# Splitting a 32-row projection into four column groups of the PE array, with a fold matmul one job later

## The diff under test

The 24 matmuls of job 12 write four column groups: chunk k goes to PSUM partitions 32 (k mod 4) and up, so that the full bank holds four partial sums. VectorE scales them into an SBUF tile V_PART (128 x 512, fp32) at the place in its order where it wrote the values before. Behind the first query job PE waits for that, and one fp32 matmul with `fold` adds the four groups into bank 3. VectorE then waits for this matmul and copies the 32 rows to V, ahead of the scale "wsc" of the pooling weights. The order of everything else is unchanged, and the semaphore a_hi, which nothing used, is dropped.

```diff
+        V_PART = w32(48400, 512)
...
+        vs_part, vs_mm = sem("vs_part"), bias_col
...
-        ORDER += [("p", V0, 0), ("wsq", 1, 0), ("wsq", 1, 1), ("n", late[1], 0), ("n", late[2], 0), ("e", V0, 0), ("p", Q0, 0)]
+        ORDER += [("p", V0, 0), ("wsq", 1, 0), ("wsq", 1, 1), ("n", late[1], 0), ("n", late[2], 0), ("e", V0, 0), ("p", Q0, 0), ("vs", 0, 0)]
         ORDER += [("wsc", 1, 0), ("whi", 1, 0), ("wlo", 1, 0), ("whi", 1, 1), ("wlo", 1, 1), ("n", late[3], 0)]
...
-                    v.tensor_scalar(V[0:TS, NT, :], bank[0:TS, :], fac[0:TS, 5:6], None, ALU.mult).then_inc(vals_out, 1)
+                    v.tensor_scalar(V_PART, bank, fac[:, 5:6], None, ALU.mult).then_inc(vs_part, 1)
+
+            def sample_values():
+
+                v.wait_ge(vs_mm, 3)
+                v.tensor_copy(V[0:TS, NT, :], ps[0:TS, 3, :]).then_inc(vals_out, 1)
...
+                elif what == "vs":
+                    sample_values()
...
                     mm.then_inc(proj_mm, 1)
+                    if p == Q0:
+                        pe.wait_ge(vs_part, 1)
+                        pe.matmul(ps[0:TS, 3, :], fold[:, :], V_PART, start=True, stop=True).then_inc(vs_mm, 1)
                     return
...
+                if (kind, b) == ("v", 0):
+                    for half in range(2):
+                        for wh, xh in TERMS:
+                            for q in range(4):
+                                k = 4 * half + q
+                                mm = pe.matmul(ps[TS * q:TS * (q + 1), bank, :], smp_hl[:, k, xh, :], WVHL[:, wh, k, :],
+                                               start=(half == 0 and (wh, xh) == TERMS[0]),
+                                               stop=(half == 1 and (wh, xh) == TERMS[-1]))
+                    mm.then_inc(proj_mm, 1)
+                    return
...
-                        elif b:
+                        else:
                             mm = pe.matmul(ps[:, bank, :], h[:, k, xh, cols], WVHL[:, wh, k, :], **se)
-                        else:
-                            mm = pe.matmul(ps[0:TS, bank, :], h[:, k, xh, :], WVHL[:, wh, k, :], **se)
```

More of the change, by code:

```diff
@@ L241, in encoder_step @@
         v_wlo, hist_set = sem("v_wlo"), sem("hist_set")
-        a_aggr, a_rstd, a_xhat, a_tr, a_full, a_hi, a_lo = (
-            sem("a_aggr"), sem("a_rstd"), sem("a_xhat"), sem("a_tr"), sem("a_full"), sem("a_hi"), sem("a_lo"))
+        vs_part, vs_mm = sem("vs_part"), bias_col
+        a_aggr, a_rstd, a_xhat, a_tr, a_full, a_lo = (
+            sem("a_aggr"), sem("a_rstd"), sem("a_xhat"), sem("a_tr"), sem("a_full"), sem("a_lo"))
         smp_hi, smp_lo = sem("smp_hi"), sem("smp_lo")
```

## What the kernel has to compute

```python
D_MODEL, SEQ, DEC_SEQ, PAST_LEN, SB_HEADS, SB_HEAD_DIM = 1024, 2048, 32, 512, 8, 64

def token_mixers(h, w_in_l, w_pool_l, pool_scale_l, hist):
    proj = h @ w_in_l                      # [u | q | k | v], 512 columns each
    u = proj[..., :POOL_WIDTH]
    ...
    v = proj[..., o + 2 * SB_WIDTH:o + 3 * SB_WIDTH].reshape(b, t, SB_HEADS, SB_HEAD_DIM)
    ...
    sb = stick_breaking_sample(q, jnp.concatenate([cache_k_l, k], axis=1),
                               jnp.concatenate([cache_v_l, v], axis=1), cache_k_l.shape[1])
```

## The kernel as it stood

| | before |
|---|---|
| time, median of two runs | 615.9 us (615.7 to 616.1) |
| profiled execution, its own time | 616.39 us |
| its span, slowest core (core 0) | 614.6 us |
| spans of the eight cores | 608.2 to 614.6 us |
| PE busy | 560.2 us (91%) |
| VectorE busy | 388.2 us (63%) |
| ScalarE busy | 313.7 us (51%) |
| mean DMA rate | 161 GB/s |
| granted TensorE clock, mean of core 0 | 0.989 |
| PE idle ahead of matmuls on w_ada, all in all | 15.0 us |

### One profiled run, no edit

The page is one execution under the profiler, slowest core; times in us unless marked ns, Lnnn a source line. Parts: engine busy times, 40 slices in busy tenths (PEclk is TensorE's granted clock), DMA queues, the critical chain, the costliest instruction groups (busy, mean ns, idle before and its releaser), DMA issues.

```text
span 614.6 us, 11747 instructions; the slowest of 8 cores (608.2 to 614.6 us)
## 1 busy us (share of the span) xinstructions
PE 560.2 (91%) x4908; PEld 370.3 (60%) x4913; DVE 388.2 (63%) x706; ACT 313.7 (51%) x415; POOL 123.9 (20%) x178
## 2 busy tenths in 40 slices
PE   0889989799999999999899999998999998999993
PEld 0444447564454454444466565567888876988893
DVE  4375566524674334226788887885777689566666
ACT  0184575541231222140468673457879897287841
POOL 2000100000000101300376664111222232610002
PEclk9999999999999999999999999999999998999997
DMA  7998611437465858330720520438756541525201
GB/s 230 330 339 264 216 53 51 139 119 259 144 206 206 285 206 237 136 128 11 264 81 1 207 70 1 138 124 298 268 194 203 202 159 49 174 111 189 96 2 70
DMA packets 21117, 99.24 MB, mean 161 GB/s; under 512 B 3072, under 2 KB 4160, under 8 KB 13512
## 3 DMA queue, kind: packets, MB, share of 16 engines
q1 hardware_dynamic: 21064, 98.48, 47.1%
HBM read 88.27 MB, written 10.21 MB: 160 GB/s over the span
## 4 chain that ended last, share of the span: by engine, by line
PE 44%; DVE 13%; ACT 10%; issue 4%; DMA 3%; POOL 2%; DVEq 0%; POOLq 0%; ACTq 0%
PE ps L1842 10%; PE ps L1840 7%; PE ps L2296 7%; ACT work L958 5%; DVE work L1466 4%; PE ps L2260 3%; PE ps L2087 3%; PE ps L2171 3%; PE ps L1761 2%; PE ps L2074 2%; PE ps L2061 2%; ACT work L948 2%; DMA work<-w_gu 1%; PE ps L1789 1%; DMA work<-w_ada 1%
## 5 line engine op out<-in xcount | busy, mean ns | idle before, releaser
L2260 PE MATMUL ps<-work 128*128 128x260 f16 (+2 forms) x1296 | 121.9, 255 | 2.4 <-DVE work L1486 2.4
L2260 PEld LDWEIGHTS ps<-work 128*128 128x128 f16 x1296 | 106.1, 98 | 15.9 <-DVE work L1486 3.4
L1842 PE MATMUL ps<-work 128*128 128x512 f16 x384 | 87.6, 384 | 0.2 <-ACT work L802 0.2
L1840 PE MATMUL ps<-work 128*128 128x512 f16 x384 | 86.1, 379 | 1.7 <-DVE work L1266 1.6
L1466 DVE SCALAR_TENSOR_TENSOR work<-work,scl 128x2048 f16<-128x2048 f32 x22 | 55.9, 2543 | 19.3 <-ACT work L958 19.3
L1842 PEld LDWEIGHTS ps<-work 128*128 128x128 f16 x384 | 37.5, 99 | 43.7 <-issue 1.9
L1840 PEld LDWEIGHTS ps<-work 128*128 128x128 f16 x384 | 36.4, 98 | 45.0 <-DVE work L1283 2.4
L2296 PE MATMUL ps<-work 128*128 128x132 f16 (+2 forms) x792 | 62.1, 238 | 1.0 <-DVE work L1642 0.5
L2296 PEld LDWEIGHTS ps<-work 128*128 128x128 f16 x792 | 55.7, 97 | 5.9 <-DVE work L1642 1.0
L662 POOL TENSOR_TENSOR stat<-stat,small 128x1 f32<-128x1 f32 (+2 forms) x25 | 4.7, 189 | 225.2 <-DVE stat L1104 225.2
L958 ACT ACTIVATE work<-work,scl 128x2048 f16<-128x2048 f32 x22 | 43.9, 1997 | 9.9 <-DVE inv L1460 9.9
(11 more groups left out here) (267 smaller groups left out, 841.1 us busy)
## 6 DMA issues: line engine op xcount, KB each, us to landing
work<-w_ada SPq DMA_DIRECT2D x24, 1024.0 KB, 7.1
work<-w_gu SPq DMA_DIRECT2D x22, 1024.0 KB, 5.4
work<-w_down SPq DMA_DIRECT2D x8, 1408.0 KB, 9.6
work<-x_all SPq DMA_DIRECT2D x16, 512.0 KB, 7.3
work<-w_in SPq DMA_DIRECT2D x2, 2048.0 KB, 23.0
kt_out<-work SPq DMA_DIRECT2D x4, 1024.0 KB, 7.9
v_out<-work SPq DMA_DIRECT2D x4, 1024.0 KB, 11.2
work<-w_o SPq DMA_DIRECT2D x1, 4096.0 KB, 15.6
```

What stands on the lines that cost most here:

```text
L1840: mm = pe.matmul(ps[:, bank, 0:BLK if b else TS], WKHL[:, wh, i, k, :], h[:, k, xh, :], **se)
L1842: mm = pe.matmul(ps[:, bank, :], h[:, k, xh, cols], WVHL[:, wh, k, :], **se)
L2260: mm = pe.matmul(ps[:, 2 * (u % 3) + w, cols], ghl(j)[:, wh, w, k, :], H2[:, k, xh, cols], start=(k == 0 and (wh, xh) == (0, 0)), stop=(k ...
```

## Expected

PE was taken to bound the kernel where the change acts. The second query job's delay of 6.1 us less 3.6 us absorbed by later waits left 2.5 us: 615.9 + 2.5 = 618.4 us, range 616.0 to 620.6.

## On the chip

Change in run time: +4.9%.

| | before | after |
|---|---|---|
| time, median | 616.1 us | 645.3 us |
| ratio after to before | | 1.049 (95% interval 1.0473 to 1.0506) |
| profiled execution, its own time | 616.39 us | 644.37 us |
| spans of the eight cores | 608.2 to 614.6 us | 612.2 to 642.7 us |

The kernel became 4.9% slower, 29.2 us, where 618.4 us was forecast.

What follows compares the result with a forecast made beforehand.

Steps and rivals of the forecast that it cites:

- The shorter job: Sample rows' value job: its 24 matmuls take 1.4 us instead of 5.4; first query job moves from 100.42 to 98.3 us.
- The wait of PE for the scaled sums: Behind the first query job: PE stands from about 102 to 108.1 us, until VectorE has written V_PART.
- The fold matmul: Behind the first query job: the added fp32 matmul with 512 columns costs about 1.1 us.
- The start of the second query job: After wait and fold, the second query job starts near 109.2 us instead of 103.2, 6 us late.
- What comes back: Ahead of pooling jobs and first transposes: earlier PE waits of 1.8, 0.4 and 1.4 us absorb 3.6 us of the delay.
- The net delay: Whole kernel: 6.1 us of delay less 3.6 us absorbed leaves 2.5 us, with no slack seen behind it.
- strongest way to a time that isn't slower: VectorE's eviction comes early enough that the fold waits for nothing; kernel keeps 4.0 - 1.1 = 2.9 us, for 613.0 us.
- a time past 628 us: Whole kernel: much slower would take a whole further missed load; slower by over 2% was given chance 0.02.

## Looking back

### Why the prediction was wrong

**The step that failed.** The prediction found the pause, and took it for lost time only: PE would stand from about 102 to 108 us for the scaled partial sums, later waits would give most of it back, and 2.5 us would stay. It put nothing in its sum for what PE's clock does during and after such a pause. That was the main cause of the outcome, some 28 of the 29.2 us. In the changed kernel PE stood 5.22 us, the granted clock fell to 0.50, came back to full within some 5 us of work, and at about 116 us went to 0.81 on three of the four pairs of cores (on 41 of 48 pairs over all executions counted), where it stayed until about 278 us. Between two cores of the same execution, one with and one without the stretch at 0.81, the same matmuls started 26.2 us apart at its end.

**What shows it.** With 24 added matmuls in the pause, and every wait left as it was, the changed kernel took 617.1 us instead of 645.3. The kernel before, given a pause of 4.88 us and nothing else, took 644.25 us as a median of six executions, of which one took 617.3 us. With VectorE's scaling moved ahead of its two norm tiles the pause went away and the time was 616.7 us; with the fold two query jobs later it was 617.1 us. With the job in one column group as before, and pause and fold left, it was 646.5 us. So the loss needs the pause, the pause alone brings it in most executions, and no part of the column groups in it is seen.

**The terms of the sum.**

- The shorter job: forecast 1.4 us instead of 5.4, measured 1.5. The first query job moved up by about 2 us, as forecast, since it waits for VectorE's part of the own rows. Right.
- The wait of PE for the scaled sums: forecast 6 us, measured 1.48 us for the norm matmul ahead of it and 5.22 us after it. Right in size.
- The fold matmul: forecast 1.1 us. It takes 1.05 us at full clock, but 1.91 us where it ran, behind the pause.
- The start of the second query job: forecast 109.2 instead of 103.2, which is 6.0 us (the sum went on with 6.1). With the pause filled it came 5.9 us late. Right.
- What comes back: forecast 3.6 us, from 1.8, 0.4 and 1.4 us of waits ahead of the pooling jobs and the transposes. From the start of the sample job to the transposes behind the pooling jobs PE took 36.8 us before (95.13 to 131.93) and 38.6 us (95.09 to 133.73) with the pause filled. So of 5.9 us 1.8 were left and 4.1 came back: these waits went, and matmuls in a row overlap where a wait had parted them. The net delay is 1.8 us against a forecast of 2.5; the whole kernel was 0.23% slower in that run (1.4 us).
- The clock at 0.50: on a core of the changed kernel that did not go to 0.81 the same way took 40.9 us (95.32 to 136.19), 2.2 us more than with the pause filled. Missing from the forecast.
- The clock at 0.81: the remaining 26 us (645.3 less 617.1 and 2.2). Missing from the forecast.

**The other side.** The prediction also named its strongest way to a time that isn't slower: if the fold waited for nothing, the kernel would keep 4.0 us of the shorter job less 1.1 us for the fold, for 613.0 us. With the scaling moved early that condition was met, and the kernel took 616.7 us, 0.13% more than the kernel before. The shorter job set 4.0 us free, but PE then stood 1.75 us ahead of the first query job and 1.48 us ahead of the small norm matmul behind it. That matmul needs squares from ScalarE which came no sooner than before, and the prediction had no such wait. With the fold on top, the second query job started 0.6 us later than before (8.65 against 8.02 us behind the start of the sample job), and PE waited 1.76 us for ScalarE ahead of the pooling jobs as before. The forecast that a time past 628 us would take a whole further missed load was wrong too; a wait of 5 us was enough.

**Was it to be read before?** Half of it. The clock's fall to 0.50 was in the trace of before: on core 0, PE was busy for 0.51 us in 86 to 88 us, and 90 to 92 us show 0.50.

```profile
86.00:88.00 2.00, 0.51 (x3) 0.31 (x3) 2.00 (x2) 2.00 (x6) 0.00 (x0) 1.00 0.00 0
...
90.00:92.00 2.00, 2.00 (x6) 0.73 (x5) 1.15 (x2) 1.12 (x3) 0.00 (x0) 0.50 0.91 340
```

The Trainium skill, page "TensorE: Matmul & The Clock Gate", section "HAM oscillation — how this bites in real kernels", describes waits between bursts of matmuls after which the burst starts at the low clock. The traces agree, with 0.50 behind the pause. With the stretch at 0.50 alone the changed kernel would have lost 2.2 us more, not 28. No stretch at 0.81 followed the dip in the trace of before (the mean clock of its cores was 0.989 to 0.994), so that trace did not show it.

**What stays open.** Why the clock goes to 0.81 after the restart, on some pairs of cores and not on others, no run shows. The changed kernel had 41 of 48 pairs at a mean clock of 0.94, the pause alone 5 of 20, and the pause with the shortened job but no fold 8 of 32; with the fold and the job in one column group it was 25 of 28. Something that comes with the fold makes more pairs fall, and it wasn't settled whether it is the fp32 matmul, or VectorE and ScalarE, which were 2.3 to 2.7 us later because VectorE waited for it and then copied. It hardly matters to the time, since one fallen pair sets it.

### What to carry to other kernels

A wait that is put into a PE that was working without gaps is not priced by its length: look at the granted clock of every core behind it, and weigh a dependency by how long PE stands. Put the consumer behind PE work that needs nothing from the producer, or let the producer go first on its own engine; here a move of one entry or of one line changed 645 to 617 us. And ask of shortened work what the engine will wait for next: here two waits of 1.75 and 1.48 us took most of the 4.0 us that the shorter job set free, and the fold took the rest.

### What was not expected of the hardware

- There is a third clock. After the pause, PE of core 0 ran at full clock for about 4 us, and then at 0.81 for some 160 us, in which it was busy nearly all the time (150.00 of the 150 us from 120 to 270 us). The Trainium skill, page "TensorE: Matmul & The Clock Gate", section "Seeing it yourself", tells of a peak-current limiter that takes a whole die to 13/16 of the clock soon after a third core on it starts dense matmuls, and holds it while the load lasts. The level agrees (0.81). Its extent and its end do not: in the execution profiled here cores 2 and 3 stayed at full clock while cores 0 and 1 of the same die fell, and the clock was back at 1.00 in 280 to 300 us with PE busy for 19.58 of 20 us. The kernel before keeps PE busy for 557 to 560 us of its span on all eight cores, at mean clocks of 0.989 to 0.994. What went ahead of the fall in these runs was the restart after the pause; with the pause filled or avoided none of 104 pairs fell.
- It goes by pairs of cores: the two cores of a pair had mean clocks within 0.007 of each other wherever one was at 0.94.
- 24 matmuls in four column groups kept PE busy for 1.48 us, and in one column group for 5.35 us.
